# Grouped heads: a tile's first turn ahead of the next tile's scores, its low parts ahead of both maxima

### What is the reference?

```python
def gqa_attend(q, k, v):                      # 8 query heads on 2 key/value heads
    s = jnp.einsum('bqkgd,btkd->bkgqt', q * ATTN_SCALE, k)
    p = jax.nn.softmax(s, axis=-1)
    return jnp.einsum('bkgqt,btkd->bqkgd', p, v)

def diff_attend(q, k, v, lam):                # 4 heads, two maps each
    p = jax.nn.softmax(jnp.einsum('bqhmd,bthmd->bhmqt', q * ATTN_SCALE, k), axis=-1)
    w = p[:, :, 0] - lam * p[:, :, 1]
    return jnp.einsum('bhqt,bthe->bqhe', w, v)
...
# latent queries see [context ; latent] keys, context queries the context keys
y = merge_branches(h, o_gqa, o_diff, cu, ...)  # with a convolution branch
x = x + gt1 * y
x = x + gt2 * swiglu(...)                      # context stream too, in layer 0
```

### What does the change do?

In the heads j < 4, TensorE turns the first map of tile g before the scores of tile g + 1 instead of after them. VectorE makes the low parts of that map before the two maxima of tile g + 1 instead of after them. The differential heads keep their order.

```diff
@@ TensorE, attention
                     after = items[g + 1] if g + 1 < len(items) else None
+                    if j < 4:
+                        turn_probs((l, g, 0), 2 * (g % 2), k0, "pg")
                     if after:
                         scores(l, g + 1, after[0], after[2], after[3])
-                    turn_probs((l, g, 0), 2 * (g % 2), k0, "pg" if j < 4 else "pn")
+                    if j >= 4:
+                        turn_probs((l, g, 0), 2 * (g % 2), k0, "pn")
                     slot(j, 2 * i)
@@ VectorE, attention
                     after = items[g + 1] if g + 1 < len(items) else None
+                    if j < 4:
+                        turned_lo((l, g, 0), PTS[0], P * (i % 2), k0)
                     if after:
                         maximum(0, g + 1, after[3])
-                    if after:
                         maximum(1, g + 1, after[3])
-                    turned_lo((l, g, 0), PTS[0], P * (i % 2), k0)
+                    if j >= 4:
+                        turned_lo((l, g, 0), PTS[0], P * (i % 2), k0)
                     if j < 4:
                         slot(j + 1, 2 * i)
```

### What does the profiler show before the change?

The page is one execution under the profiler, slowest core; times in us unless marked ns, Lnnn a source line. Parts: engine busy times, 40 slices in busy tenths (PEclk is TensorE's granted clock), DMA queues, the critical chain, the costliest instruction groups (busy, mean ns, idle before and its releaser), DMA issues.

```text
span 2358.7 us, 32869 instructions
## 1 busy us (share of the span) xinstructions
PE 2286.4 (97%) x12848; PEld 2070.0 (88%) x12848; DVE 1361.8 (58%) x2069; ACT 1017.1 (43%) x1992; POOL 851.5 (36%) x594
## 2 busy tenths in 40 slices
PE   6999999999999989999999999999999999999999
PEld 4889899999999989999999997778878877888887
DVE  5666677699967754654342446768879844111111
ACT  5666666642253242212212237666763354322222
POOL 2566211100034424443343336752220254444443
PEclk9999999999999999999999999999999999999999
DMA  7101111032224424443433331111103332333333
GB/s 266 42 28 32 32 46 37 28 112 77 72 81 153 147 70 132 121 126 111 139 117 120 102 95 54 37 45 46 45 32 112 94 111 90 107 99 98 97 93 97
DMA packets 134809, 208.96 MB, mean 89 GB/s; under 512 B 12544, under 2 KB 66048, under 8 KB 134400
## 3 DMA queue, kind: packets, MB, share of 16 engines
q1 hardware_dynamic: 134656, 206.86, 27.7%
HBM read 202.62 MB, written 4.19 MB: 88 GB/s over the span
## 4 chain that ended last, share of the span: by engine, by line
PE 80%; DVE 12%; ACT 4%; issue 2%; DMA 1%; POOL 1%; SPq 1%; DVEq 0%; ACTq 0%
PE acc L726 21%; PE acc L728 20%; PE acc L727 20%; DVE X L1871 5%; PE sco L927 3%; PE aux L728 3%; PE aux L727 3%; PE aux L726 3%; PE aux L940 3%; ACT M L1198 2%; PE acc L962 1%; DVE M L1737 1%; DVE NM L1783 1%; DVE RB L1737 1%; PE aux L905 1%
## 5 line engine op out<-in xcount | busy, mean ns | idle before, releaser
L618 POOL TENSOR_TENSOR WLO<-STG,WHI 128x512 fp32r<-128x512 f32 (+2 forms) x500 | 689.2, 1399 | 1392.7 <-ACT WHI L1194 1229.0
L726 PE MATMUL acc<-H,WHI 128*128 128x384 f32 (+2 forms) x1976 | 712.4, 361 | 16.9 <-DVE H L2036 8.6
L728 PE MATMUL acc<-H,WLO 128*128 128x384 f32 (+2 forms) x1976 | 694.4, 351 | 0.0
L727 PE MATMUL acc<-H,WHI 128*128 128x384 f32 (+2 forms) x1976 | 694.0, 351 | 0.0
L1194 ACT ACTIVATE WHI<-STG 128x512 fp32r<-128x512 f32 (+2 forms) x616 | 330.5, 585 | 391.2 <-PE acc L728 357.6
L726 PEld LDWEIGHTS acc<-H,WHI 128*128 128x128 f32 x1976 | 373.4, 189 | 49.4 <-issue 18.0
L727 PEld LDWEIGHTS acc<-H,WHI 128*128 128x128 f32 x1976 | 373.9, 189 | 24.2 <-issue 0.2
L728 PEld LDWEIGHTS acc<-H,WLO 128*128 128x128 f32 x1976 | 372.8, 189 | 25.2
L726 PE MATMUL acc<-RB,WHI 128*128 128x384 f32 (+1 forms) x816 | 288.6, 354 | 3.2 <-DVE RB L1737 1.4
L1737 DVE TENSOR_TENSOR T<-G,acc 128x384 f32<-128x384 f32 (+1 forms) x101 | 60.2, 596 | 394.6 <-PE acc L728 294.6
L728 PE MATMUL acc<-RB,WLO 128*128 128x384 f32 (+1 forms) x816 | 287.6, 352 | 0.0
(11 more groups left out here) (163 smaller groups left out, 2811.2 us busy)
## 6 DMA issues: line engine op xcount, KB each, us to landing
STG<-in_w_fi SPq DMA_DIRECT2D x176, 256.0 KB, 2.7
M<-in_w_mod SPq DMA_DIRECT2D x56, 512.0 KB, 4.6
STG<-in_w_in SPq DMA_DIRECT2D x104, 256.0 KB, 2.7
STG<-in_w_gate SPq DMA_DIRECT2D x96, 256.0 KB, 2.7
STG<-in_w_fo SPq DMA_DIRECT2D x64, 256.0 KB, 2.7
STG<-in_w_br SPq DMA_DIRECT2D x96, 128.0 KB, 2.1
FIRST<-in_w_mod SPq DMA_DIRECT2D x8, 1024.0 KB, 15.8
SOONB<-in_w_mod SPq DMA_DIRECT2D x16, 512.0 KB, 3.5
```

Of the source, the lines that this page charges most:

```text
L618: nc.gpsimd.tensor_tensor(WLO[:, s, a:a + w], STG[:, g, a:a + w], WHI[:, s, a:a + w].bitcast(F32), ALU.subtract).then_inc(S("w_split"), 1)
L726: nc.tensor.matmul(dst, lh, rh, start=first, stop=False)
L727: nc.tensor.matmul(dst, lh, rl, start=False, stop=False)
L728: return nc.tensor.matmul(dst, ll, rh, start=False, stop=last)
```

### What were the times without the change?

| | |
|---|---|
| time, median of 3 runs | 2362.42 us (2361.87 to 2362.43) |
| profiled execution, own time | 2360.47 us |
| its span | 2358.7 us |
| TensorE busy | 2286.4 us, 97% |
| VectorE busy | 1361.8 us, 58% |
| ScalarE busy | 1017.1 us, 43% |
| GpSimd busy | 851.5 us, 36% |
| granted TensorE clock, mean | 0.994 |

### What did the forecast say?

TensorE, busy 97% of the span, was taken to bound the kernel, so each new wait is paid in full. 4 + 2 + 4.5 - 3.5 = +7 us, taken as +5.6, gave 2368 us, range 2362.5 to 2372.5.

### Did it help?

New time over old: 1.0086, so slower.

The changed kernel takes 2383.64 us (median of 4 runs, 2380.62 to 2384.74) against 2362.43 us before: the ratio is 1.0086, with a 95% interval of 1.0074 to 1.0098. By the ratio that is 20.3 us slower, by the medians 21.2 us. The profiled execution took 2384.74 us, with a span of 2382.9 us.

A forecast was written before the change was run, and what follows sets the result against it.

The forecast's parts named there:

- The step that said where the loss lies: Ends of heads in layer 0: the moved turn waits 1.5 us for GpSimd's scaled map, against 0.19 us; 4 us lost.
- The start of each layer: First turn already waits, now the second tile's scores wait behind it: 2.8 us lost in layer 1, 1.7 us in layer 0.
- the 3.5 us of gains: Both layers: auxiliary banks free 2 us earlier remove waits for VectorE's low parts and some for the next query projection.
- the waits that should have been absorbed: Whole sum: other waits behind them absorb part of the added waits, so +7 us was taken as +5.6.
- one of 0.7 us: Ends of heads in layer 1: scaling ends after the scores would start, some 0.7 us on three joints, 2 us in all.

### Why the direction was right and the size wrong

The kernel became slower, as forecast, but by 20 us and not by 6: 2383.64 us, where 2368 us was forecast and a range of 2362.5 to 2372.5 us.

**Main cause.** TensorE runs its list in order and is the bound. The change puts the turn of a tile in front of the next scores, so whatever the turn waits for now holds the scores up as well, and the scores are the start of everything that the next turn needs. Two chains close this loop: scores, maximum, exponential, reciprocal, GpSimd's scaling, next turn (6.69 us once round), and scores, both exponentials, high and low parts of the previous second map, auxiliary bank free, next turn (6.37 us, seen once the scaling was short). Wherever TensorE's own work between two turns is shorter, it waits. Where VectorE is busy with the norm of the next head's query when the scores are ready, it is VectorE's list that makes the map late: where one head passes to the next in layer 1, one wait of 0.9 us comes from there and one from the loop. Turns waited 17.5 us for GpSimd in the profile, against 2.6 us before. With the scalings cut from 2.2 us to 0.6 us (the rest of each map left unscaled), in both orders, the gap between the orders fell from 20.3 us to 9.9 us by the ratios. With the second map's copies cut as well, the attention parts of the changed kernel's trace (from the first head to the first differential one, both layers) came down by another 8.5 us, but the whole time by only 1.9 us by the ratios, which is within noise, and the same cut was not made in the old order. So the runs show that about half of the gap hangs on the long scalings; that the second map's banks hold most of the other half rests on the traces alone. With TensorE's part of the change alone the kernel took 2385.76 us, so VectorE's new order does not cause the loss.

**The step that said where the loss lies: right as far as it went.** I had said that the first turn needs the scaled map and loses the 1.3 us of scores that covered it, and put 4 us on the three places in layer 0 where a head ends. The turns there waited 1.06, 1.60 and 1.59 us, 3.9 us more than in the same places before.

**The start of each layer: mechanism right, sized too small.** I had 2.8 us for layer 1 and 1.7 us for layer 0; the traces show 4.6 and 2.7 us. In layer 1 the waits grew by 2.8 us (3.95 against 1.12 us), and most of the rest is the clock: the mean granted clock was 0.83 over 10 us around and behind the first wait, which costs 1.7 us, where it was 1.00 before. With the first tile of each layer in the old order the kernel took 2378.77 us, 6.6 us less by the ratios and 4.8 us less by the traces, and the clock stayed at 1.00.
**The step that failed: the 3.5 us of gains, and the waits that should have been absorbed.** I set against the loss that auxiliary banks come free 2 us sooner, so that waits for the low parts go, and took off another 1.4 us because part of the added waits should be absorbed by others behind them. The waits for the low parts did shrink, by 3.2 us (from 4.6 to 2.3 us at the turns, from 2.7 to 1.8 us at the scores). But they were not gained: the next turn waits for the scaled map whatever was saved in between. In the inner heads of layer 1, where gain and loss should have cancelled, each head became 1.0 us longer: 1.0 us of waits for low parts went, and two waits of 0.9 us for GpSimd came where I had counted one of 0.7 us. With TensorE's part of the change alone the turns waited 11.4 us for low parts and 11.2 us for GpSimd; with VectorE's part too it was 2.3 and 17.5 us, so of 9.1 us taken away 6.3 us came back. The bank release that I booked as a gain was also a condition of the turn that I had moved: freed by the previous tile's second map, it held the turns for 8.7 us in all, in 12 places, once the scaling was short.

**The term that was missing: the last grouped head.** I looked at the turn's map and not at its banks. In that head a bank is held for the query norm of the first differential head until 1589.5 us, so the turn waited 2.88 us instead of 0.93 us, with the scores behind it and a clock of 0.68 after it; in layer 0 a like turn waited 1.05 us for VectorE. With that head alone in the old order the kernel took 2375.48 us, 7.8 us less by the ratios, of which I had foreseen two waits, of 1.3 us in layer 0 and 0.7 us in layer 1.

Part by part of the two traces: the starts had 4.5 us forecast and 7.3 us found. All that lies behind them had 2.5 us forecast, net of gains and before the 1.4 us taken off, and 12.8 us found, 5.1 us in the heads between and 7.7 us in the last heads.

### What carries over to other kernels?

When an instruction is moved ahead on the engine that sets the time, list all that it waits for (its data, and the buffer that it writes) at its new place, and then ask whether the instructions that it now holds up are the start of the chain that feeds its next round. If they are, measure the length of that loop in the trace and compare it with the bound engine's own work per round: where the work is shorter, the difference is paid each time, and a wait removed beside the longest chain mostly comes back as a wait for that chain. Look also for a second chain of nearly the same length, which caps what shortening the first can give. An independent piece of work in front of a waiting instruction is worth up to its full duration.

### What did the runs show that I had not expected?

A wait of under 3 us can cost more than its length: behind waits of 1.88 and 2.88 us on TensorE the granted clock fell to 0.83 over 10 us and 0.68 over 5 us, 1.7 us and 1.6 us of matmul time. A wait of 2.07 us shortly after the first did not bring it down again (1.00 in the 10 us from 1470 us on), nor did the waits of 1.6 us in layer 0 (1.00).

Two chains had nearly the same length, one through four engines (6.69 us) and one through three (6.37 us, in the kernel with short scalings), and the trace of the changed kernel named only the longer as what the turns waited for. GpSimd's scaling took 2.21 us for 768 columns, 0.92 to 0.97 us for 256 and 0.60 us for 128.
